# A decoder layer on eight cores: relative bias loaded for 64 partitions and copied by GpSimd, LayerNorm rows spread by TensorE

### Which function is being tuned?

```python
bias = rel_bias[_t5_bucket(jnp.maximum(dist, 0))].transpose(2, 0, 1)
logits = jnp.einsum('bhcqd,bhckd->bhcqk', q_blk, kt).astype(jnp.float32) * scale
logits = logits + bias[None, :, None].astype(jnp.float32)
logits = jnp.where((dist >= 0)[None, None, None], logits, -jnp.inf)
p = jax.nn.softmax(logits, axis=-1)
p = (p[:, :, 0] - lam * p[:, :, 1]).astype(vt.dtype)
...
mix = jnp.einsum('bse,ed->bsd', jnp.concatenate([attn, conv], axis=-1), w_out[layer])
x = _layer_norm(DEEPNORM_ALPHA * x + mix, ln1_g[layer], ln1_b[layer])
...
u = u_table[e]                 # e: 8 heads x 16 best experts of each token
act = jax.nn.gelu(jnp.einsum('td,thkd->thk', xc, u), approximate=False)
ffn = jnp.einsum('thk,thkd->td', g * act, v_table[e])
x = _layer_norm(DEEPNORM_ALPHA * x + ffn, ln2_g[layer], ln2_b[layer])
```

### What was edited?

The bias rows of a head are loaded once, into partitions 0 to 63; GpSimd adds the padding mask twice, once into partitions 64 to 127 and once in place. The LayerNorm factors come as 16 rows of 512 in one load of 32 KB; TensorE multiplies them with 0/1 matrices, which spreads a row over 64 partitions. VectorE reads the first LayerNorm's factors from PSUM; ScalarE copies the second's to SBUF after the 25th GELU. Filler matmuls (keep_clock) around the first LayerNorm give way to these. The dots write their product over the u row in place of a junk tile, with no wait for the dot before. The room of the first LayerNorm's factors and of the junk tile becomes a 19th slot, free from the last X unit on.

```diff
-ROOMS = RAW_SLOTS + KEY_SLOTS + 6 + LATE_KEY_SLOTS
+ROOMS = RAW_SLOTS + KEY_SLOTS + 7 + LATE_KEY_SLOTS
-LN_BANK = 3
+LN_BANK = 7
+GB_ROWS = 16
+GB1_BANKS = ((0, 1), (2, 3))
+GB2_BANKS = ((3, 2), (0, 1))
+GB2_AT = 24
...
-           + [at("O", 0)] + [at("O", 3)] * 3 + [at("O", 7)] + [at("K", 14)] * LATE_KEY_SLOTS + [at("X", 7)])
+           + [at("O", 0)] + [at("O", 3)] * 3 + [at("O", 7)] + [at("K", 14)] * LATE_KEY_SLOTS + [at("X", 7)] * 2)
...
-    gb1 = place("gb1", [P, 2, HALF], F32, PT)[0]
-    junk = place("junk", [P, D], F32, PT)[0]
+    gb_rows_s, e_ = place("gb_rows_s", [GB_ROWS, CB], F32, HI + 4 * UK * CB * 4)[0::2]
+    row_pick, e_ = place("row_pick", [GB_ROWS, GB_ROWS, OWN], F32, e_)[0::2]
...
             def mask_bias(h):
-                pool.wait_ge(bias_in[h % 2], 32 * (h // 2 + 1))
-                b = bias_t[:, h % 2, :]
-                nc.gpsimd.tensor_tensor(b, b, pad_s, ALU.add).then_inc(bias_ok, 1)
+                pool.wait_ge(bias_in[h % 2], 16 * (h // 2 + 1))
+                b = bias_t[0:OWN, h % 2, :]
+                nc.gpsimd.tensor_tensor(bias_t[OWN:P, h % 2, :], b, pad_s[0:OWN, :], ALU.add).then_inc(bias_ok, 1)
+                pool.wait_ge(bias_ok, 2 * h + 1)
+                nc.gpsimd.tensor_tensor(b, b, pad_s[0:OWN, :], ALU.add).then_inc(bias_ok, 1)
+
+            def pick_rows():
+                pool.wait_ge(unit_used, at("X", 5) + 1)
+                pool.wait_ge(consts, 7)
+                nc.gpsimd.tensor_copy(row_pick[:, :, :], ident[0:GB_ROWS, 0:GB_ROWS].unsqueeze(2).broadcast_to([GB_ROWS, GB_ROWS, OWN])).then_inc(pick_ok, 1)
...
             def load_bias(h):
-                for m in range(2):
-                    act.dma_start(bias_t[m * OWN:(m + 1) * OWN, h % 2, :],
-                                  bass.AP(bias_rows, h * BV, [[1, OWN], [1, T]])).then_inc(bias_in[h % 2], 16)
+                act.dma_start(bias_t[0:OWN, h % 2, :], bass.AP(bias_rows, h * BV, [[1, OWN], [1, T]])).then_inc(bias_in[h % 2], 16)
...
-            def load_last_norm():
+            def load_norm_rows():
                 act.wait_ge(unit_used, at("X", 5) + 1)
-                act.dma_start(gb2[:, :, :], gb_second).then_inc(gb2_in, 16)
-
-            def load_first_norm():
-                act.wait_ge(unit_used, at("X", 7) + 1)
-                act.dma_start(gb1[:, :, :], gb_first).then_inc(gb1_in, 16)
+                act.dma_start(gb_rows_s[:, :], gb_rows).then_inc(gb_in, 16)
+
+            def keep_last_norm():
+                act.wait_ge(gb2_ps, 4)
+                for part in range(2):
+                    for b in range(2):
+                        nc.scalar.activation(gb2[:, part, b * CB:(b + 1) * CB], psum[:, GB2_BANKS[part][b], :], ACT.Copy).then_inc(gb2_ok, 1)
...
+            def norm_rows(row, bank):
+                for h in range(2):
+                    last = nc.tensor.matmul(psum[h * OWN:(h + 1) * OWN, bank, :], row_pick[:, row + h, :], gb_rows_s[:, :], start=True, stop=True)
+                return last
+
+            def first_norm_rows(part):
+                pe.wait_ge(gb_in, 16)
+                pe.wait_ge(pick_ok, 1)
+                for b in range(2):
+                    norm_rows(4 * part + 2 * b, GB1_BANKS[part][b]).then_inc(gb1_ok, 1)
+
+            def last_norm_rows():
+                for part in range(2):
+                    for b in range(2):
+                        norm_rows(8 + 4 * part + 2 * b, GB2_BANKS[part][b]).then_inc(gb2_ps, 1)
...
-            then("A", 15, keep_clock, 7, X1_BANKS[3])
+            then("A", 15, first_norm_rows, 0)
             then("A", 15, join_first)
-            then("A", 15, keep_clock, 10, X1_BANKS[3])
+            then("A", 15, first_norm_rows, 1)
             then("A", 15, x1_transposes, 0)
-            then("A", 15, keep_clock, 2, X1_BANKS[3])
+            then("A", 15, keep_clock, 2, PV_BANK)
...
             pe.wait_ge(qs2_ok, 4)
+            last_norm_rows()
...
-                dve.wait_ge(bias_ok, h + 1)
+                dve.wait_ge(bias_ok, 2 * h + 2)
...
-                    step(nc.vector.scalar_tensor_tensor(x1[:, cols], x1[:, cols], ln_mean[:, :], gb1[:, 0, cols], ALU.subtract, ALU.mult))
+                    step(nc.vector.scalar_tensor_tensor(x1[:, cols], x1[:, cols], ln_mean[:, :], psum[:, GB1_BANKS[0][b], :], ALU.subtract, ALU.mult))
...
             def dot(j):
                 s = j % len(u_slots)
                 dve.wait_ge(u_in[s], 16 * (j // len(u_slots) + 1))
-                if j:
-                    dve.wait_ge(dot_ok, j)
-                nc.vector.scalar_tensor_tensor(junk[:, :], row_buffer(u_slots[s]), 1.0, x1[:, :], ALU.mult, ALU.mult,
-                                               accum_out=dots[:, j:j + 1]).then_inc(dot_ok, 1)
+                row = row_buffer(u_slots[s])
+                nc.vector.scalar_tensor_tensor(row, row, 1.0, x1[:, :], ALU.mult, ALU.mult, accum_out=dots[:, j:j + 1]).then_inc(dot_ok, 1)
```

More of the change, by code:

```diff
@@ L195, in layer @@
 def layer(nc, x_tailT, x_restT, x_loads, x_own, par, lam_rows, weights, rel_bias_t,
-          gb_first, keys_t, peer_u, peer_v, gb_second, out):
+          gb_rows, keys_t, peer_u, peer_v, out):
     bias_rows = nc.dram_tensor("bias_rows", [HEADS, BV], F32, kind="Internal")
@@ L274, in layer @@
              + [MISC, KT_AT, KT_AT + SLOT_BYTES, QBLK, EX]
-             + [ACTT + (KEY_SLOTS + n) * SLOT_BYTES for n in range(LATE_KEY_SLOTS)] + [PT + SLOT_BYTES])
+             + [ACTT + (KEY_SLOTS + n) * SLOT_BYTES for n in range(LATE_KEY_SLOTS)] + [PT, PT + SLOT_BYTES])
     assert MISC + SLOT_BYTES <= PR_END and EX + SLOT_BYTES <= BIAS_END and QBLK + SLOT_BYTES <= CONV_END
@@ L285, in layer @@
     keysT = place("keysT", [P, 2 * PH, NK], F32, PX + SLOT_BYTES)[0]
-    gb1 = place("gb1", [P, 2, HALF], F32, PT)[0]
-    junk = place("junk", [P, D], F32, PT)[0]
-    assert PT + 2 * SLOT_BYTES == PT_END
+    gb_rows_s, e_ = place("gb_rows_s", [GB_ROWS, CB], F32, HI + 4 * UK * CB * 4)[0::2]
+    row_pick, e_ = place("row_pick", [GB_ROWS, GB_ROWS, OWN], F32, e_)[0::2]
+    assert e_ <= HI_END and PT + 2 * SLOT_BYTES == PT_END
     qpT, e_ = place("qpT", [P, 2, 4, OWN], F32, PX)[0::2]
@@ L365, in layer @@
             "ms_ok", "ms_std", "ms_rec", "attn_ok", "attn_t"))
-        own_in, gb1_in, gb2_in, keys_in = sem("own_in"), sem("gb1_in"), sem("gb2_in"), sem("keys_in")
+        own_in, gb_in, keys_in = sem("own_in"), sem("gb_in"), sem("keys_in")
+        pick_ok, gb1_ok, gb2_ps, gb2_ok = sem("pick_ok"), sem("gb1_ok"), sem("gb2_ps"), sem("gb2_ok")
         ln_in, ln_stat, ln_halves, ln_step = sem("ln_in"), sem("ln_stat"), sem("ln_halves"), sem("ln_step")
@@ L476, in mask_bias @@
             def mask_bias(h):
-                pool.wait_ge(bias_in[h % 2], 32 * (h // 2 + 1))
-                b = bias_t[:, h % 2, :]
-                nc.gpsimd.tensor_tensor(b, b, pad_s, ALU.add).then_inc(bias_ok, 1)
+                pool.wait_ge(bias_in[h % 2], 16 * (h // 2 + 1))
[7 more added lines that the diff above has]
+                nc.gpsimd.tensor_copy(row_pick[:, :, :], ident[0:GB_ROWS, 0:GB_ROWS].unsqueeze(2).broadcast_to([GB_ROWS, GB_ROWS, OWN])).then_inc(pick_ok, 1)
             def last_columns():
-                pool.wait_ge(gb2_in, 16)
+                pool.wait_ge(gb2_ok, 4)
                 pool.wait_ge(y_z, 1)
@@ L515, in _ @@
                 mask_bias(h)
+            pick_rows()
             pool.wait_ge(idx_first, 1)
@@ L772, in _ @@
                 if n == 11:
-                    then("X", 7, load_last_norm)
-            then("X", 7, load_first_norm)
+                    then("X", 7, load_norm_rows)
             then("V", 15, head_squares)
@@ L797, in _ @@
                 nc.scalar.activation(gelu[:, j:j + 1], dots[:, j:j + 1], ACT.Gelu).then_inc(gelu_ok, 1)
+                if j == GB2_AT:
+                    keep_last_norm()
                 for g, dots_before in ROUTE_AFTER.items():
@@ L1320, in first_norm @@
                 step(nc.vector.reciprocal(ln_rstd[:, :], ln_rstd[:, :]))
-                dve.wait_ge(gb1_in, 16)
                 for b in range(2):
                     cols = slice(b * CB, (b + 1) * CB)
+                    dve.wait_ge(gb1_ok, 3 + b)
                     step.wait(b)
-                    step(nc.vector.scalar_tensor_tensor(x1[:, cols], x1[:, cols], ln_mean[:, :], gb1[:, 0, cols], ALU.subtract, ALU.mult))
+                    step(nc.vector.scalar_tensor_tensor(x1[:, cols], x1[:, cols], ln_mean[:, :], psum[:, GB1_BANKS[0][b], :], ALU.subtract, ALU.mult))
                     step.wait()
-                    nc.vector.scalar_tensor_tensor(x1[:, cols], x1[:, cols], ln_rstd[:, :], gb1[:, 1, cols], ALU.mult, ALU.add).then_inc(ln_y, 1)
+                    nc.vector.scalar_tensor_tensor(x1[:, cols], x1[:, cols], ln_rstd[:, :], psum[:, GB1_BANKS[1][b], :], ALU.mult, ALU.add).then_inc(ln_y, 1)
             route = Steps(dve, rt)
@@ L1540, in _ @@
```

(7 more changed lines are left out.)

### Where does the old version spend its time?

The page is one execution under the profiler, slowest core; times in us unless marked ns, Lnnn a source line. Parts: engine busy times, 40 slices in busy tenths (PEclk is TensorE's granted clock), DMA queues, the critical chain, the costliest instruction groups (busy, mean ns, idle before and its releaser), DMA issues.

```text
span 719.8 us, 5870 instructions; the slowest of 8 cores (711.3 to 719.8 us)
## 1 busy us (share of the span) xinstructions
PE 511.7 (71%) x2142; PEld 256.2 (36%) x2142; DVE 368.8 (51%) x670; ACT 139.2 (19%) x247; POOL 145.9 (20%) x150
## 2 busy tenths in 40 slices
PE   7889989999999999718655454656555555554554
PEld 6667646678477845203111010111111111111112
DVE  3675879997411012545565846734444444443444
ACT  4565453425322210301010100100000000000001
POOL 1001000020000000235233432433332233333300
PEclk9999999999999999959956665565656566555567
DMA  8999998769999999999999999999999999999992
GB/s 226 318 331 294 320 325 283 206 164 275 325 340 336 335 321 338 333 336 339 329 331 337 336 334 333 331 337 338 337 336 332 333 334 341 331 341 326 336 342 81
DMA packets 33789, 225.36 MB, mean 313 GB/s; under 512 B 3928, under 2 KB 4952, under 8 KB 7392
## 3 DMA queue, kind: packets, MB, share of 16 engines
q0 software_dynamic: 18432, 134.23, 55.0%
q1 hardware_dynamic: 12912, 84.15, 35.9%
q10 hardware_dynamic: 2416, 6.61, 3.9%
HBM read 224.43 MB, written 0.54 MB: 313 GB/s over the span
## 4 chain that ended last, share of the span: by engine, by line
DMA 51%; PE 33%; DVE 6%; issue 5%; POOL 2%; ACT 1%; SPq 0%; DVEq 0%; ACTq 0%
DMA raw<-peer_u,idx 42%; PE psum L822 6%; PE psum L884 6%; PE psum L835 6%; DMA raw<-weights 5%; PE psum L923 4%; DMA raw<-peer_v,idx 3%; PE psum L848 3%; POOL raw L496 2%; PE psum L907 2%; PE psum L858 2%; DVE junk L1419 1%; PE psum L964 1%; PE psum L974 1%; DVE raw_low L1136 1%
## 5 line engine op out<-in xcount | busy, mean ns | idle before, releaser
L1096 PE MATMUL psum<-raw,spread 128*64 128x512 f32 x512 | 202.1, 933 | 165.7 <-DMA raw<-peer_v,idx 153.4
L1419 DVE SCALAR_TENSOR_TENSOR junk<-raw,x 128x2048 f32<-128x2048 f32 x64 | 146.6, 2291 | 183.7 <-DMA raw<-peer_u,idx 183.7
L1096 PEld LDWEIGHTS psum<-raw,spread 128*64 128x64 f32 x512 | 48.6, 187 | 317.6 <-DVE spread L1428 183.2
L496 POOL DMA_INDIRECT raw<-peer_u,idx x64 | 60.1, 939 | 351.3 <-DVE junk L1419 222.4
L1136 DVE TENSOR_TENSOR raw_low<-raw,hi 128x1024 fp32r<-128x1024 f32 x55 | 65.2, 1222 | 48.9 <-ACT hi L548 48.9
L797 ACT ACTIVATE gelu<-dots 128x1 f32<-128x1 f32 x64 | 12.5, 202 | 347.9 <-DVE junk L1419 347.8
L496 POOL DMA_INDIRECT raw<-peer_v,idx x64 | 70.5, 1102 | 19.5 <-issue 18.6
L548 ACT ACTIVATE hi<-raw 128x1024 fp32r<-128x1024 f32 x55 | 55.6, 1054 | 47.8 <-DMA raw<-weights 42.1
L822 PE MATMUL psum<-actT,hi 128*128 128x512 f32 x128 | 41.2, 404 | 6.9 <-DVE raw_low L1129 3.6
L480 POOL TENSOR_TENSOR bias_t<-bias_t,pars 128x512 f32<-128x512 f32 x8 | 11.2, 1398 | 169.3 <-DMA bias_t<-bias_rows 169.3
L848 PE MATMUL psum<-hi,actT 128*94 128x512 f32 x128 | 40.0, 394 | 2.6 <-DVE raw_low L1136 2.5
(11 more groups left out here) (184 smaller groups left out, 498.8 us busy)
## 6 DMA issues: line engine op xcount, KB each, us to landing
raw<-weights SPq DMA_DIRECT2D x71, 1024.0 KB, 16.7
raw<-x_loads SPq DMA_DIRECT2D x4, 1024.0 KB, 17.0
x_rest<-x_restT SPq DMA_DIRECT2D x3, 832.0 KB, 17.9
bias_t<-bias_rows ACTq DMA_DIRECT2D x16, 128.0 KB, 7.4
gb<-gb_second ACTq DMA_DIRECT2D x1, 1024.0 KB, 12.0
gb<-gb_first ACTq DMA_DIRECT2D x1, 1024.0 KB, 13.0
keysT<-keys_t ACTq DMA_DIRECT2D x1, 1024.0 KB, 10.9
raw<-peer_u,idx POOLq DMA_INDIRECT x64, 22.4
```

Source lines behind the costliest of these rows:

```text
L496: nc.gpsimd.indirect_dma_start(row_buffer(slots[s]), None, table[0], bass.IndirectOffsetOnAxis(idx[:, j:j + 1], 0)).then_inc(arrived[s], 16)
L1096: last = nc.tensor.matmul(psum[h * OWN:(h + 1) * OWN, ACC[b], :], spread[:, j % SPREADS, :], row_buffer(v_slots[j % len(v_slots)])[:, (2 * ...
L1419: nc.vector.scalar_tensor_tensor(junk[:, :], row_buffer(u_slots[s]), 1.0, x1[:, :], ALU.mult, ALU.mult, accum_out=dots[:, j:j + 1]).then_i ...
```

### How fast was the old version?

| what | value |
|---|---|
| median time of three runs | 719.58 us |
| time of the profiled execution | 721.68 us |
| its span on the slowest core | 719.8 us |
| spans of the eight cores | 711.3 to 719.8 us |
| TensorE matmul busy | 511.7 us (71%) |
| VectorE / ScalarE / GpSimd busy | 368.8 / 139.2 / 145.9 us |
| moved by DMA | 225.36 MB, mean 313 GB/s |
| chain of waits that ended last | DMA 51%, PE 33%, DVE 6%, issue 5% |
| gathers of u rows in that chain | 42% |

### What did the forecast say?

The prediction took the kernel to be bound by its DMA transfers from 190 us on. It summed 719.6 - 6.2 - 0.2 = 713.2 us, with a range from 710.0 to 716.4 us.

### Faster or slower?

New time over old: 0.9966, so close to no change.

Over 20 runs each, the kernel before took 721.23 us in the median and the kernel after 718.79 us. The ratio is 0.9966, with a 95% interval from 0.9956 to 0.9975: 2.4 us less. The prediction was 713.2 us, 6.4 us less.

The account below looks back on a forecast made before the run.

Parts of the forecast that it names:

- a byte taken out of the queues after 190 us brings everything behind it forward: From 190 us on, DMA engines are saturated, so removing two LayerNorm loads, net 2.065 MB at 335 GB/s, saves 6.2 us.
- TensorE waits for weights from 302 to 335 us: From 302 to 335 us TensorE is busy only 14.66 of 33 us at 335 GB/s, because it waits for weights.
- The bias loads worth 0 to 1 us: Eight of sixteen 128 KB loads removed, between about 110 and 171 us, where weight loads wait for slots: 0 to 1 us.
- the added work is small or has slack: Sixteen short matmuls, four ScalarE copies and eight more GpSimd additions replace fillers or fit into waiting time.
- The way in which it might have been slower: Second GpSimd addition, 1.3 us, delays every head's softmax, starving weight loads: 10.4 us more, 723.8 us; slower by over 0.3%: chance 0.03.
- The 19th slot and the dots in place: In the gather stage, the slot gained and dots written in place change little, since the queues are already full.

### Why was the prediction wrong, point by point?

**That a byte taken out of the queues after 190 us brings everything behind it forward: this is the step that failed.** The forecast was 2.065 MB at 335 GB/s, or 6.2 us; the whole change, with 3.1 MB less to move, brought 2.4 us. I took the DMA engines' 0.98 to 1.00 busy from 190 us on as proof of one queue that moves up when something leaves it. It was one for only as long as each stage had something to move. The kernel is in two parts there: weight loads, which wait for slots that TensorE frees, and 134.2 MB of gathers, which wait for the experts, chosen at the end of TensorE's chain. The weight loads' queue was itself waiting for slots before the change, 28.5 of the 30 us from 240 to 270 us on the slowest core; the loads of other queues, the LayerNorm factors among them, kept the DMA engines full beside it: 2.9 MB on ScalarE's queue in these 30 us before, 1.0 MB after. And what is saved ahead of the gathers counts only as far as weight loads are left when the gathers can begin. In the kernel before that was little: 1.11 MB of weights moved from 300 to 310 us, with the gathers free to go from 301.4 us. In the kernel after it was 0.10 MB.

**The main cause of the 2.4 us in place of 6.4.** The change put the kernel 2.66 MB ahead at 190 us, worth 8 us. It lost 1.46 MB from 240 to 270 us, where the rate fell to 257 to 303 GB/s (318 to 335 before) since TensorE, full with 10.00 of 10 us up to 260 us, freed slots too slowly, and where before the two removed loads of 1 MB had filled the time. It lost another 0.6 MB from 300 to 320 us at 307 GB/s, where the weights were used up and the gathers just starting. Near the end, at 680 us, 0.78 MB of lead was left, which is 2.3 us.

That TensorE's chain is the cause is shown by shortening it: with one of three products left out of the map stage (TensorE's products with the softmax maps, from 194 us) in both kernels, the chain was about 15 us earlier (first gather at 277.34 and 278.43 us in the mean, against 291.84 and 293.89 us on the same chip with the product in and one half of the change), the rate from 240 to 260 us and from 300 to 320 us was back at 332 to 343 GB/s, and the same change was worth 8.0 us by the traces (the mean end of the last sum, 701.10 and 693.07 us) and some 7.5 us by the measured times, where the kernel after has only two, 706.41 and 707.97 us. (The 2.4 us are from another chip; on this one the change without its bias part, with all products in, brought 1.3 us.) The shorter chain alone gave the kernel before nothing (ratio 0.9999): it was bound by bytes. That the margin was thin, and that the change took more bytes than it held, is how I read this together with the 1.11 MB.

Filling only the first hole, with the sub-keys' 1 MB moved there from 257 us, brought nothing beyond the kernel after (0.9975 of the time before, against 0.9966): the rate from 290 to 300 us fell to 235 GB/s instead.

**That TensorE waits for weights from 302 to 335 us: wrong, and the trace had it.** TensorE's wait from 303 to 321 us before ends so:

```profile
302.70 0.66 PE L1008 MATMUL psum<-ident,qs 128*128 128x128 f32 x4
320.91 1.13 PE L1017 MATMUL psum<-keysT,qpT 128*64 128x128 f32 x8 [17.55 <-DVE qpT L1354]
```

It is a VectorE reduction that TensorE waits for, and VectorE works in order and was waiting for the first gathered rows:

```profile
317.95 2.29 DVE L1419 SCALAR_TENSOR_TENSOR junk<-raw,x 128x2048 f32<-128x2048 f32 x1 [9.04 <-DMA raw<-peer_u,idx]
320.17 0.08 DVE L1419 DVE_READ_ACCUMULATOR junk<-raw,x 128x1 f32 x1
320.17 0.68 DVE L1354 TENSOR_REDUCE qpT<-psum 128x256 f32<-128x512 f32 x1
```

The weights had all moved by some 310 us. Read this way, the wait would have shown that the loads have hardly any lead over the chain.

**The bias loads worth 0 to 1 us:** wrong in sign. The bias part alone took 1.3 us more (ratio 1.0018, interval 1.0005 to 1.0031), and why is open. The reason given, that nothing is limited by transfers there, does not hold in full: alone it gave a lead of 0.70 MB at 190 us, and all of it was lost from 240 to 260 us, where the loads wait for slots. Nor did all of these loads lie between 110 and 171 us: four of the sixteen are issued at 53 to 59 us, the other twelve from 129 to 171 us.

**That the added work is small or has slack:** nearly, but one piece lay on the chain. The matmuls that spread the LayerNorm rows took the place of filler matmuls, and contract over 16 rows only. The granted clock fell from 1.00 to 0.79 in the 10 us behind them, and the first gather started 1.95 us later. With the same matmuls over 128 rows, zeros in 112, clock and first gather were back at 1.00 and 293.61 us, and the kernel took 0.9955 of the time before (0.9936 to 0.9975). That interval overlaps the one of the change as it is (0.9956 to 0.9975), so a gain in time is not shown.

**The way in which it might have been slower**, the second GpSimd addition delaying eight softmaxes: it did not happen. The map stage, which needs all eight, starts at 194.28 us in the mean of the cores, before and after alike.

**The 19th slot and the dots in place:** the gather stage ran at 335 to 336 GB/s from 350 us on in both kernels, and a dot took 2292 ns (2291 before). As predicted, no effect is seen there.

### What carries over to other kernels?

A DMA share of 1.00 does not say that saved bytes are saved time: look for what the transfers behind the saved ones wait for, slots or indices, and count how many bytes are still to be moved when the next dependent stage may begin. Here some 1.1 MB of weights were left at 300 us, or 3.3 us, and the change brought 2.4 us. It is a ceiling and no estimate: the lead of 0.70 MB that the bias part alone gave fits under it and brought nothing. To find the cap, shorten the compute chain in a test kernel, with and without the change: if the change's worth jumps (here from 2.4 to some 8 us), the chain was the cap. And a load that sits where the queue waits for slots costs less than its bytes: 0.92 MB of zeros took 2.1 to 2.7 us less there than in the gather stage. So removing it is worth less too.

### What did the runs show of the hardware?

- The granted clock fell behind matmuls over 16 rows, with TensorE as busy as ever. On core 0 of the kernel after, it was busy 10.00 of 10 us from 270 to 280 us and 9.25 of 10 us from 280 to 290 us, and the granted clock of the latter was 0.66; on core 6 it was 0.69, and 1.00 with 128 rows in place of 16. The mean of the eight cores was 0.76 to 0.86 in each of the five traces with 16 rows whose chain was not shortened, and 1.00 in those with 128 rows or with the fillers. The Trainium skill, "TensorE: Matmul & The Clock Gate", section "What's actually happening", has the clock gate follow how busy TensorE has been recently; by the busy time that the profile shows it should have stayed at 2.4 GHz, and the measurement says that it did not.
- An addition of GpSimd on 64 partitions takes as long as one on 128: 1.27 us at the least, against 1.28 us. So spreading by two half-size additions at least doubles GpSimd's time for it: on core 6 the eight additions of before took 11.2 us and the sixteen of after 27.6 us, part of which is the contention below.
- VectorE's subtractions ran at about half speed while GpSimd added the bias of the first two heads. Core 6, before and then after; after, GpSimd's additions lie from 64.4 to 74.1 us:

```profile
64.60 2.35 DVE L1136 TENSOR_TENSOR raw_low<-raw,hi 128x1024 fp32r<-128x1024 f32 x2
```

```profile
66.12 4.55 DVE L1171 TENSOR_TENSOR raw_low<-raw,hi 128x1024 fp32r<-128x1024 f32 x2
```

  The Trainium skill, "SBUF — State Buffer", section "SBUF: two separate sides", says that VectorE with two inputs in SBUF and a GpSimd operation that reads SBUF take turns on one port pair, each holding it for a whole instruction. By that rule one waits for the other; the trace agrees, with 4.55 us for two subtractions in place of 2.35, and 2.15 to 2.95 us for each of GpSimd's four additions in place of 1.27.
- The share of the DMA engines can read 1.00 at less than the full rate. From 260 to 270 us of the kernel after it is 1.00 in the mean of the cores, at 303 GB/s, against 1.00 at 342 GB/s from 270 to 280 us. The packets of the weight queue, 7.3 KB each, took 394 ns in the mean in the first stretch and 342 ns in the second, while their median was 312 and 309 ns: some packets took much longer, and most did not. What held them is not shown. The share alone hides such a hole, and the GB/s beside it show it.
